# Later stores of cast weight pieces, a ring of eleven weight slots, half the DMA descriptor scratch

### What does this kernel compute?

```python
def swiglu(x, w_gate, w_up, w_down):
    return (jax.nn.silu(x @ w_gate) * (x @ w_up)) @ w_down

for layer in range(DEPTH):                       # 2
    f = swiglu(rms_norm(h, norm_ffn[layer, 0, 0]), ...)      # 1024 -> 2816 -> 1024
    h = h + 0.5 * rms_norm(f, norm_ffn[layer, 0, 1])
    hn = rms_norm(h, norm_mix[layer, 0])
    m = rglru_mixer(hn, ...) if layer % 2 == 0 else swa_sink_attention(hn, ...)
    h = h + rms_norm(m, norm_mix[layer, 1])
    f = swiglu(rms_norm(h, norm_ffn[layer, 1, 0]), ...)
    h = h + 0.5 * rms_norm(f, norm_ffn[layer, 1, 1])
```

### What was edited?

The ring gets eleven slots in place of nine. A piece's store stands in the SyncE order at the piece's own first use by TensorE, not at the first use of the piece three ahead of it. The descriptor scratch of the GpSimd DMA queue in SBUF is 8192 bytes a partition, where the default is 16384.

```diff
-NWS = 9
+NWS = 11
@@ build_program
-    nc = bass.Bass("TRN2", target_bir_lowering=False)
+    nc = bass.Bass("TRN2", target_bir_lowering=False, dynamic_dma_scratch_size=8192)
@@ build_program
         store_at = {}
         for n in range(len(pieces)):
             if keeps[n]:
-                store_at.setdefault(first_use[max(n - 3, 0)], []).append(n)
+                store_at.setdefault(first_use[n], []).append(n)
```

### What did one profiled run look like?

How to read it: one execution, slowest core, us unless ns; L and a number is a source line. 1 busy time by engine, 2 the same in 40 slices (tenths; PEclk the granted TensorE clock), 3 DMA queues, 4 the chain that set the end, 5 groups by cost and what they waited for, 6 DMA issues and landing times.

```text
span 4671.2 us, 75654 instructions; the slowest of 8 cores (4653.9 to 4671.2 us)
## 1 busy us (share of the span) xinstructions
PE 4494.2 (96%) x24052; PEld 2062.8 (44%) x24512; DVE 2536.8 (54%) x5125; ACT 1905.5 (41%) x3773; POOL 772.7 (17%) x829
## 2 busy tenths in 40 slices
PE   7999999988989999999999999999999999999998
PEld 3444444433444444444444444444444444444443
DVE  4566626664436763557435666275652666536652
ACT  2556214443127631355314562144521646225441
POOL 1221103351010000145000000032500000004140
PEclk9999999999999999999999999999999999999999
DMA  9999987799984444544746445445365545453554
GB/s 169 175 195 228 234 210 207 161 241 231 222 202 150 150 149 143 154 142 143 204 143 179 150 138 159 139 142 180 113 204 151 166 150 156 145 153 122 166 153 120
DMA packets 256176, 786.87 MB, mean 168 GB/s; under 512 B 27056, under 2 KB 27312, under 8 KB 255792
## 3 DMA queue, kind: packets, MB, share of 16 engines
q1 hardware_dynamic: 210144, 649.34, 43.4%
q0 software_dynamic: 45648, 132.67, 18.7%
HBM read 782.94 MB, written 114.82 MB: 192 GB/s over the span
## 4 chain that ended last, share of the span: by engine, by line
PE 82%; DMA 10%; DVE 4%; issue 2%; ACT 1%; POOL 1%; DVEq 0%; SPq 0%; ACTq 0%; POOLq 0%
PE psall L655 56%; PE psall L677 21%; DMA W<-wdn 3%; DMA W<-wgu 2%; PE psall L750 1%; DMA outT<-X 1%; PE psall L632 1%; DMA bgu<-W 1%; DVE XN L1045 1%; PE psall L712 1%; DMA W<-bgu 1%; DMA bdn<-W 1%; PE psall L772 1%; DVE BIG L1067 1%; DVE HY L1067 1%
## 5 line engine op out<-in xcount | busy, mean ns | idle before, releaser
L655 PE MATMUL psall<-XN,W 128*128 128x512 bf16 x12560 | 2829.2, 380 | 60.4 <-DMA W<-bgu 16.7
L655 PEld LDWEIGHTS psall<-XN,W 128*128 128x128 bf16 x12864 | 1248.4, 98 | 1544.7 <-issue 76.5
L677 PE MATMUL psall<-BIG,W 128*128 128x512 bf16 x5504 | 1236.4, 381 | 31.3 <-DMA W<-wdn 20.5
L793 ACT ACTIVATE SG<-psall 128x512 f32<-128x512 f32 x704 | 417.6, 596 | 1407.0 <-PE psall L655 1340.4
L677 PEld LDWEIGHTS psall<-BIG,W 128*128 128x128 bf16 x5632 | 543.0, 98 | 676.1 <-issue 40.1
L1011 DVE SCALAR_TENSOR_TENSOR SG<-SG,psall 128x512 f32<-128x512 f32 x704 | 477.6, 684 | 568.3 <-ACT SG L793 567.1
L1016 DVE TENSOR_TENSOR BIG<-SG,psall 128x512 bf16<-128x512 f32 x704 | 478.8, 685 | 298.8 <-PE psall L655 293.9
L501 POOL TENSOR_TENSOR X<-FB,X 128x512 f32<-128x512 f32 x120 | 152.5, 1272 | 2058.2 <-DVE FB L1029 2056.8
L801 ACT ACTIVATE FB<-psall 128x512 f32<-128x512 f32 x256 | 152.5, 596 | 816.9 <-PE psall L677 805.5
L975 DVE TENSOR_SCALAR NR<-psall 128x128 f32<-128x128 f32 x96 | 27.7, 288 | 834.3 <-PE psall L632 834.3
L1045 DVE SCALAR_TENSOR_TENSOR XN<-X,PV,psall 128x512 bf16<-128x512 f32 x336 | 231.1, 742 | 31.1 <-PE psall L696 31.1
(11 more groups left out here) (118 smaller groups left out, 2910.6 us busy)
## 6 DMA issues: line engine op xcount, KB each, us to landing
W<-bgu SPq DMA_DIRECT2D x572, 512.0 KB, 4.5
W<-bdn SPq DMA_DIRECT2D x416, 352.0 KB, 3.2
W<-bmix SPq DMA_DIRECT2D x147, 512.0 KB, 4.0
W<-wgu POOLq DMA_DIRECT2D x132, 512.0 KB, 14.3
bgu<-W SPq DMA_DIRECT2D x88, 512.0 KB, 11.9
W<-wdn POOLq DMA_DIRECT2D x96, 352.0 KB, 11.1
bdn<-W SPq DMA_DIRECT2D x64, 352.0 KB, 9.6
X<-xT SPq DMA_DIRECT2D x16, 1024.0 KB, 16.8
```

The costliest lines, as they stand in the source:

```text
L655: ins = pe.e.matmul(PS[b], lhsT=w[:, col + kc * 128:col + (kc + 1) * 128], rhs=src[:, kc, :], start=(kc == 0), stop=(kc == NCH - 1))
L677: ins = pe.e.matmul(PS[b], lhsT=w[:, f * 128:(f + 1) * 128], rhs=A[s][:, j, :], start=(j == 0), stop=(j == NFF - 1))
L793: a(out=SG[s][:, j % 2, :], in_=PS[b], func=AF.Tanh, scale=0.5).then_inc(p["tanh"], 1)
```

### How fast was the old version?

| what | value |
| --- | --- |
| time, median of 3 runs | 4797.44 us (4774.47 to 5448.08) |
| profiled execution, its time | 4672.77 us |
| its span (slowest core) | 4671.2 us |
| TensorE matmuls busy | 4494.2 us (96% of the span) |
| VectorE, ScalarE, GpSimd busy | 54%, 41%, 17% |
| DMA: bytes, rate | 786.87 MB, mean 168 GB/s |
| DMA: HBM queue of SyncE; cast queue of GpSimd (share of 16 engines) | 43.4%; 18.7% |
| granted TensorE clock, the eight cores | 0.991 to 0.993 of full speed |

### Faster or slower?

New time over old: 0.9957, so close to no change.

The kernel after takes 4658.93 us (median of 7 runs); against the runs of before beside it the ratio is 0.9957, with a 95% interval of 0.9941 to 0.9973, so some 20 us are gone. The 4797.44 us given for before is a median that contains disturbed runs; the undisturbed runs of before beside it took 4676.76 and 4680.15 us, and the ratio compares with those. The span of the profiled execution fell from 4671.2 to 4652.4 us, at the same 786.87 MB and the same instructions on TensorE.

A forecast was written before the change was run, and what follows sets the result against it. TensorE, its matmuls busy 96% of the span, was taken as the bound; some 28 of 56.8 us of weight waits plus a few of clock, 0.6% of 4797, gave about 4768 us, range 4655 to 4820 us.

The forecast's parts named there:

- only waits for weights, 56.8 us, could come back, and about half of them would: TensorE's waits for weight loads, whole span: 56.8 us or 1.2% of it, of which some 28 us would come back.
- the stores' early place held up the kept loads, and moving them would free these: SyncE queue: stands 367.6 us for cast gate/up pieces; stores put back to first use no longer hold kept loads behind them.
- the two slots would about pay for the slots held longer: Weight ring: late stores outlast a piece's use by 5 to 9 us; loads issued two pieces earlier return some 7 us.
- the cast stretches would gain little and the deeper ring would help elsewhere: Inside the stretches that cast, little gain was expected; outside them the ring is simply deeper; no separate size given.
- half the scratch costs nothing: GpSimd DMA descriptor scratch: half should hold a ring of casts of this size and cost nothing in the sum.
- The strongest way to the other side: In two DMA-filled stretches, late stores hold slots and casts fall behind: some ten waits of 5 to 8 us, about 4865 us.

### Why was the prediction right in its time and wrong in its reason?

The main cause of the outcome is the ring of eleven slots. With the ring and half the scratch, and the stores left early, the kernel took 0.9939 of the time before (0.9926 to 0.9953), and TensorE's waits for weights fell from 49.9 to 14.9 us (mean of the cores). With late stores alone it took 1.0041 (1.0015 to 1.0066; 1.0024 without one run of 4727.14 us that stands apart from the other five), and with half the scratch alone 0.9992 (0.9982 to 1.0002). The whole change, at 0.9957, lies between: the ring's gain less a part that the late stores seem to take.

Point by point:

- **The time: 4768 us forecast, 0.6% off 4797 us; 4658.93 us measured.** The change was forecast well, 0.6% against 0.43%. The time itself is 109 us below the forecast and 4 us above the lower end of the range, because 4797.44 us was too high a start: the same 0.6% off the 4678 us that before took beside it gives 4650 us. That the range held the result is owed to its width.
- **That only waits for weights, 56.8 us, could come back, and about half of them would.** Right in size: they fell by 30.9 us, from 56.8 to 25.9 us, on the slowest core, where 28 us were forecast. The half was not worked out from anything, and it came from the ring and not from the queue, so its fit is luck. The time gained was smaller than the waits won, some 20 us of 4678, since 16.0 us of waiting for GpSimd's attention work came in their place.
- **That the stores' early place held up the kept loads, and moving them would free these.** As the source of the gain this is wrong, and this step failed. SyncE did wait 367.6 us for cast pieces to land, and with late stores alone this fell to 134.7 us, but the kernel became slower by 0.24 to 0.41%. With the ring of eleven and early stores SyncE still waited 268.2 us, and TensorE had only 19.2 us of waits for weights. A long wait in a queue was read as a delay of TensorE. The step holds in one place: with late stores alone the wait for kept mixer pieces fell from 12.8 to 0.6 us (mean of the cores), but waits for ScalarE and GpSimd took its room.
- **What held the kept loads up in its place.** Before, TensorE's longest wait for a weight piece is 16.7 us, for a kept gate/up piece. The chain of before shows what that piece stood behind (start us, us, what):

```profile
1071.67 12.93 DMA W<-wdn
1084.66 12.12 DMA bdn<-W
...
1097.85 19.55 DMA outT<-X
...
1117.94 33.15 DMA W<-bgu
```

  SyncE stood at a store until its piece had landed, then at a load until that store had ended and its slot was free, then at the next input tile's load until the last tile's running sum, which that load overwrites, was stored; and the kept piece then took 33.15 us to land among casts and stores. So an early store has a part in this chain, but a later one doesn't shorten it: with late stores alone the waits for kept gate/up pieces rose from 14.0 to 21.8 us (mean of the cores). The ring does: with eleven slots and early stores they were 0.5 us.
- **That the two slots would about pay for the slots held longer.** Wrong in size and role. The slots are held longer, as forecast: GpSimd waits 292.2 us for gate/up stores where it waited 123.7. But two slots are worth more than that: with half the scratch and early stores they bring 0.61%, and the late stores take 0.16 to 0.18 points of it back in two comparisons whose intervals overlap.
- **That the cast stretches would gain little and the deeper ring would help elsewhere.** The other way round. Behind 1440 us, where nothing is cast, TensorE's waits were 33.8 us before and 33.7 after (mean of the cores). Of 16.6 us won, 15.4 lie between 1080 and 1440 us, where the first block's pieces are cast for the third tile and stored.
- **That half the scratch costs nothing.** Right, 0.9992.
- **The strongest way to the other side, that late stores let the cast loads fall behind TensorE.** Late stores alone do cost time, at under a third of the price forecast (0.24 to 0.41% slower, where 4865 on 4797 us is 1.4%). But it is the kept gate/up pieces that come later (14.0 to 21.8 us), more than the cast ones (6.0 to 8.7 us, all means of the cores), and the ring outweighs it.

The gain from 1080 to 1200 us is read best from the granted clock beside the waits. Core 4 of the kernel before, of the kernel after, and of the one with the ring and early stores (us, PE busy (x), PEld, DVE, ACT and POOL likewise, PEclk, DMA share, GB/s):

```profile
1080.00:1200.00 120.00, 101.38 (x550) 46.06 (x558) 54.54 (x102) 29.00 (x51) 13.04 (x19) 0.93 0.99 242
```

```profile
1080.00:1200.00 120.00, 107.74 (x581) 49.14 (x590) 58.54 (x107) 29.07 (x51) 14.75 (x21) 0.96 0.97 240
```

```profile
1080.00:1200.00 120.00, 115.00 (x557) 52.35 (x566) 53.65 (x87) 24.45 (x42) 17.71 (x28) 1.00 1.02 236
```

Where TensorE waits 16.7 us at a stretch (before), the granted clock averages 0.93 of full speed from 1080 to 1200 us; with one wait of 10.1 us (after) it is 0.96; with waits of 2.8 us at most (ring and early stores; this is that kernel's fastest core) it stays at 1.00. As means of the cores the three are 0.935, 0.964 and 0.996, and from 1200 to 1440 us 0.976, 1.000 and 0.994. A mean below 1.00 holds time at the lower level, 1.2 GHz in place of 2.4: the first twenty matmuls behind the 16.7 us wait took 0.32 us each, the next 35 took 0.22 us. So a wait costs more than its row says, and this fits the means of the cores, where the waits fell by 16.6 us and the spans by 21.6 us (4662.0 to 4640.4).

What stays open is the stretch from 840 to 1080 us. Its waits are 18.6 to 20.3 us (mean of the cores) in every kernel of the table, with another releaser each: kept mixer pieces before, GpSimd's multiply after, ScalarE behind the input tile's load with early stores. Giving the early stores back to the pieces of the last block, which are cast there, removed the wait for GpSimd and left 19.3 us. That the running sum's store and the next tile's load are what ends last there is read from the chain of the kernel with the ring and early stores; a kernel that moves these two transfers wasn't tried.

### What carries over to other kernels?

Before you count a queue's waiting as a cost, ask which load behind it lands too late: taking 233 of 367.6 us of SyncE waiting away made this kernel no faster, while the landing of a few loads was worth 30.9 us. Here a store that frees a slot did better issued as soon as its data had landed; one that begins with the use holds the slot longer, and if another engine issues the loads in order, its own work waits behind that. When a wait vanishes and the stretch isn't shorter, look at what TensorE waits for in its place before the gain is booked.

### What did the runs show of the hardware that was not expected?

- Two more slots for loads in flight hardly made full DMA engines faster. From 222 to 490 us the mean rate was 213.5 GB/s before and 214.8 in the kernel after, while the median landing of a 512 KB cast rose from 15.5 to 20.7 us (means of the cores). It is the ring's doing: with eleven slots and early stores it was 20.3 us at 218.3 GB/s, with nine slots and late stores 16.4 us at 206.4 GB/s. The Trainium skill, "DMA: Bandwidth & Descriptors", section "Queues, rings and completion order", states that each DMA engine takes the queue rows that have work in turn, a packet at a time. Longer landings at one rate would come of any way of sharing full engines, so they don't test this; no run here shows the turns themselves.
- Half the descriptor scratch, 8192 bytes a partition, changed neither the issue of a cast (537 ns against 538) nor the time (0.9992, 0.9982 to 1.0002). The Trainium skill, "SBUF — State Buffer", section "SBUF size: 192, 224, or 256?", counts 16 KiB a partition off for these descriptors. Here half of it was enough for nine slots and, by the issue of 539 ns with eleven slots and early stores, for eleven; the other 8192 bytes are just two ring slots of 2048 bf16 values.
